# First and fourth projection blocks of attention and mLSTM transposed by DMA as 16-bit planes instead of on TensorE

**Profiler page.** How to read it: one execution, slowest core, us unless ns; L and a number is a source line. 1 busy time by engine, 2 the same in 40 slices (tenths; PEclk the granted TensorE clock), 3 DMA queues, 4 the chain that set the end, 5 groups by cost and what they waited for, 6 DMA issues and landing times.

```text
span 1557.7 us, 19048 instructions
## 1 busy us (share of the span) xinstructions
PE 1544.1 (99%) x7323; PEld 1280.6 (82%) x7323; DVE 990.4 (64%) x1227; ACT 809.5 (52%) x1016; POOL 239.8 (15%) x275
## 2 busy tenths in 40 slices
PE   8999999999999999999999999999999999999999
PEld 6788888888888888888878888888888888788887
DVE  5555566666655656466676655668956666895664
ACT  5544465455444544456756544565466446536542
POOL 2342010013420344000002442101000000100000
PEclk9999999999999999999999999999999999999999
DMA  9865664167557674664446756564524556442443
GB/s 290 258 209 169 239 212 143 59 219 235 181 197 249 196 231 144 216 209 162 162 149 202 241 175 205 194 223 162 188 83 162 191 171 247 163 166 104 163 169 128
DMA packets 235879, 290.78 MB, mean 187 GB/s; under 512 B 55037, under 2 KB 149413, under 8 KB 235808
## 3 DMA queue, kind: packets, MB, share of 16 engines
q1 hardware_dynamic: 233536, 282.81, 54.1%
q0 software_dynamic: 2128, 6.97, 1.5%
q10 hardware_dynamic: 144, 0.03, 0.0%
HBM read 277.20 MB, written 1.06 MB: 179 GB/s over the span
## 4 chain that ended last, share of the span: by engine, by line
PE 94%; DVE 2%; ACT 2%; DMA 1%; POOL 1%; issue 1%; SPq 0%; ACTq 0%; DVEq 0%; POOLq 0%
PE ACC L890 24%; PE ACC L897 24%; PE ACC L891 24%; PE ZB L1054 2%; PE ACC L1084 2%; PE ACC L1086 2%; PE ACC L1085 2%; PE TB L927 2%; PE ACC L1184 1%; PE ACC L818 1%; PE ACC L1186 1%; PE ACC L1185 1%; PE TB L915 1%; PE ACC L973 1%; PE ACC L974 1%; PE ACC L980 1%
## 5 line engine op out<-in xcount | busy, mean ns | idle before, releaser
L2135 DVE TENSOR_TENSOR WL<-RAW,WH 128x2048 fp32r<-128x2048 f32 (+2 forms) x256 | 511.0, 2036 | 204.9 <-ACT WH L1464 204.1
L890 PE MATMUL ACC<-WH,XH 128*128 128x512 f32 (+2 forms) x1272 | 492.3, 388 | 2.3 <-ACT WH L1464 2.0
L1464 ACT ACTIVATE WH<-RAW 128x2048 fp32r<-128x2048 f32 (+3 forms) x254 | 419.2, 1698 | 139.4 <-PE ACC L897 99.5
L891 PE MATMUL ACC<-WH,XL 128*128 128x512 f32 (+2 forms) x1272 | 488.7, 385 | 0.0
L897 PE MATMUL ACC<-WL,XH 128*128 128x512 f32 (+2 forms) x1272 | 335.2, 385 | 0.0
L890 PEld LDWEIGHTS ACC<-WH,XH 128*128 128x128 f32 x1272 | 239.2, 188 | 53.1 <-ACT WH L1464 2.4
L891 PEld LDWEIGHTS ACC<-WH,XL 128*128 128x128 f32 x1272 | 239.2, 188 | 46.3
L897 PEld LDWEIGHTS ACC<-WL,XH 128*128 128x128 f32 x1272 | 236.8, 188 | 47.8 <-DVE WL L2135 0.2
L1568 ACT ACTIVATE SIDE<-ACC,RX 128x256 f32<-128x256 f32 x88 | 41.1, 472 | 207.8 <-PE ACC L897 207.7
L2058 POOL COPY HID<-TURNED 128x512 uint16<-128x512 uint16 x88 | 112.7, 1325 | 165.9 <-DMA TURNED<-PLANES 165.9
L890 PE MATMUL ACC<-WH,HH 128*128 128x512 f32 x352 | 137.3, 390 | 0.0
(11 more groups left out here) (336 smaller groups left out, 1890.1 us busy)
## 6 DMA issues: line engine op xcount, KB each, us to landing
RAW<-w_in_in SPq DMA_DIRECT2D x66, 1024.0 KB, 6.7
RAW<-ffn_w_gate_in SPq DMA_DIRECT2D x42, 1024.0 KB, 5.1
RAW<-ffn_w_up_in SPq DMA_DIRECT2D x42, 1024.0 KB, 7.5
RAW<-ffn_w_down_in SPq DMA_DIRECT2D x32, 512.0 KB, 4.5
RAW<-ffn_w_down_in SPq DMA_DIRECT2D x16, 1024.0 KB, 7.2
RAW<-mlstm_w_in_in SPq DMA_DIRECT2D x16, 1024.0 KB, 6.3
RAW<-ffn_w_down_in SPq DMA_DIRECT2D x16, 768.0 KB, 6.1
RAW<-attn_w_in_in SPq DMA_DIRECT2D x12, 1024.0 KB, 7.2
```

The lines of the kernel that those rows point to most:

```text
L890: nc.tensor.matmul(bank, lh, wh[:, i, :], start=first and i == 0, stop=False)
L891: nc.tensor.matmul(bank, ll, wh[:, i, :], start=False, stop=False)
L1464: nc.scalar.activation(WH[:, slot, lo:hi], RAW[:, slot, lo:hi], ACT.Copy).then_inc(hi_ready, 1)
L2135: nc.vector.tensor_tensor(WL[:, slot, lo:hi], RAW[:, slot, lo:hi], WH[:, slot, lo:hi].bitcast(F32), ALU.subtract).then_inc(lo_ready, 1)
```

**Old kernel.**

| quantity | value |
| --- | --- |
| median of 3 runs | 1555.79 us (1555.71 to 1556.19) |
| profiled execution, its own time | 1559.47 us |
| its span | 1557.7 us |
| TensorE matmul busy | 1544.1 us (99%) |
| VectorE busy | 990.4 us (64%) |
| ScalarE busy | 809.5 us (52%) |
| GpSimd busy | 239.8 us (15%) |
| granted TensorE clock, mean | 0.999 |
| TensorE's share of the chain that ended last | 94% |

**Computes.**

```python
def _attn_mixer(xn, w_in, w_out, rel_bias):
    proj = (xn @ w_in).astype(jnp.float32)              # 256 x 3072
    qa, ka, va, qd, kd, vd = jnp.split(proj, idx, axis=-1)   # six blocks of 512 columns
    out_sb = _stick_breaking_attention(sb(qa), sb(ka), sb(va))        # 8 heads of 64
    out_dil = _dilated_attention(dl(qd), dl(kd), dl(vd), rel_bias)    # 8 heads of 64
    return concatenate([out_sb, out_dil]) @ w_out

def _mlstm_mixer(xn, w_in, b_gates, conv_w, head_g, w_out):
    proj = (xn @ w_in).astype(jnp.float32)
    qk, v, o, gates = jnp.split(proj, [2048, 3072, 4096], axis=-1)
    qk = jax.nn.silu(_causal_depthwise_conv(qk, conv_w))  # 4 taps along the 256 tokens
    q, k = jnp.split(qk, 2, axis=-1)
    ...
    hid = _mlstm(hd(q), hd(k), hd(v), i_pre, f_pre)
    ...
```

**Patch.** The first and fourth staged blocks of attention (qa, qd) and of the mLSTM are no longer transposed on TensorE. GpSimd splits ST into two 16-bit planes for each half of the columns, SyncE's queue transposes each half by DMA (two for a block, issued ahead of the loads of weight chunks 4 and 7), and GpSimd merges the planes, for attention into KT, for the mLSTM into QK. In attention VectorE scales the queries from KT into QZ in a new step "queries" at slots 33 and 81, and the keys' copy into KT waits for it. ScalarE's evacuation of the next staged block waits for the splits, not for transposes. In the mLSTM the taps, convolutions and SiLUs of all four staged blocks get other slots.

```diff
@@ attn_order
-                if j - 1 in (0, 1, 3, 4):
+                if j - 1 in (1, 4):
                     place(q + 2, "staged", j - 1)
 ...
+            for side in range(2):
+                place(2 * KD * (3 * side + 1) + 17, "queries", side)
@@ mlstm_order
+        STAGED_BY_DMA = (0, 3)
+        MERGED_TAPS = (0, 1, 4, 5)
 ...
-                    first, second, taken, last = {1: (9, 13, 17, 19), 4: (5, 10, 7, 17), 5: (5, 10, 7, 17)}.get(j, (5, 10, 7, 13))
-                    place(q + 2, "staged", j - 1)
-                    place(q + 2, "tap", n)
-                    place(q + 4, "tap", n + 1)
+                    by_dma = j - 1 in STAGED_BY_DMA
+                    tap, first, taken, tap2, second, last = (13, 15, 17, 17, 19, 20) if by_dma else (5, 8, 10, 7, 12, 15 if j == 2 else 17)
+                    if not by_dma:
+                        place(q + 2, "staged", j - 1)
+                    place(q + tap, "tap", n)
                     place(q + first, "conv", n)
                     place(q + taken, "silu", n)
+                    place(q + tap2, "tap", n + 1)
@@ SyncE
+            def turn_staged(turned):
+                for g in range(2):
+                    sp.wait_ge(staged_planes, 2 * at.turned + g + 1)
+                    sp.dma_start_transpose(turned[g][:, :, :, :].rearrange("p t b (k n) -> p (t b k) n", k=2),
+                                           STAGED_PLANES[g][:, :, :, :].rearrange("p t b f -> p (t b f)")).then_inc(staged_turned[g], 16)
+                at.turned += 1
 ...
                 for col in range(6):
+                    if col == 4:
+                        turn_staged(ATTN_TURNED)
                     load_cols(attn_w_in[layer], 0, KD, col * COLS, COLS)
                 for half in range(2):
+                    if half == 1:
+                        turn_staged(ATTN_TURNED)
                     load_cols(attn_w_out[layer], 0, KD, half * COLS, COLS)
@@ SyncE, mlstm
+                for n, j in enumerate(MLSTM_COLS):
+                    if n in (4, 7):
+                        turn_staged(MLSTM_TURNED)
                     load_cols(mlstm_w_in[0], 0, KD, j * COLS, COLS)
@@ ScalarE, attn, evacuate
-                        if tok == 0 and j:
+                        if tok == 0 and j in (1, 4):
+                            act.wait_ge(staged_planes, 2 if j == 1 else 4)
+                        elif tok == 0 and j:
                             act.wait_ge(groups_ready, g0 + ATTN_GROUP["staged", staged_before[j], 1] + 1)
@@ GpSimd
+            def turn_staged(taken_out, turned, merged_to):
+                pool.wait_ge(blocks_used, taken_out)
+                for g in range(2):
+                    for b in range(2):
+                        made = nc.gpsimd.tensor_copy(STAGED_PLANES[g][:, :, b, :], halves_of_all_st[:, :, g * GU:(g + 1) * GU, b])
+                    made.then_inc(staged_planes, 1)
+                at.turned += 1
+                to = merged_to.bitcast(U16).rearrange("p k (t n b) -> p k t n b", t=NTOK, b=2)
+                for g in range(2):
+                    pool.wait_ge(staged_turned[g], 16 * at.turned)
+                    for b in range(2):
+                        of = turned[g][:, :, b, :].rearrange("p t (k n) -> p k t n", k=2)
+                        merged = nc.gpsimd.tensor_copy(to[:, 2 * g:2 * g + 2, :, :, b], of)
+                    merged.then_inc(staged_merged, 1)
@@ GpSimd, attn
                 pool.dma_start(bias_dram, BROW[:, :]).then_inc(bias_stored, 16)
                 pool.wait_ge(bias_stored, 16)
                 pool.dma_start(BT[:, :, :], bias_by_query).then_inc(bias_ready, 16)
+                turn_staged(at.block + 2, ATTN_TURNED, KT[:, 0])
+                turn_staged(at.block + 5, ATTN_TURNED, KT[:, 1])
@@ GpSimd, mlstm
+                turn_staged(b0 + 2, MLSTM_TURNED, QK[:, 0:4])
+                turn_staged(b0 + 5, MLSTM_TURNED, QK[:, 4:8])
@@ VectorE, attn, staged
+                        if g == 0:
+                            dve.wait_ge(queries_scaled, j // 3 + 1)
                         src = TB[t % 2][:, :].rearrange("p (k n) -> p k n", k=2)
-                        if j in (0, 3):
-                            for odd in range(2):
-                                rows = slice(DH * odd, DH * odd + DH)
-                                ins = nc.vector.tensor_scalar(QZ[rows, j // 3, 4 * g + odd:4 * g + 4:2, :], src[rows, :, :], DH ** -0.5, None,
-                                                              ALU.mult)
 ...
+                        nc.vector.tensor_copy(KT[:, j // 3, 2 * g:2 * g + 2, :], src).then_inc(groups_used, 1)
+
+                def queries(side):
+                    for g in range(2):
+                        dve.wait_ge(staged_merged, 2 * side + g + 1)
+                        for odd in range(2):
+                            rows = slice(DH * odd, DH * odd + DH)
+                            ins = nc.vector.tensor_scalar(QZ[rows, side, 4 * g + odd:4 * g + 4:2, :], KT[rows, side, 2 * g:2 * g + 2, :],
+                                                          DH ** -0.5, None, ALU.mult)
+                    ins.then_inc(queries_scaled, 1)
```

More of the change, by code:

```diff
@@ L65, in __init__ @@
         self.staged = self.index = self.head_norm = self.side = self.branch = 0
-        self.hidden = 0
+        self.hidden = self.turned = 0
 def relative_bucket(dist, num_buckets=32, max_distance=2048):
@@ L198, in program @@
         o += HEADS * SEQ * 4
+        attn_spare = (o + 31) // 32 * 32
+        o = attn_spare + 2 * SEQ * 4
         assert o <= top[0]
@@ L283, in program @@
         YC = sb("YC", [P, 2, 2 * SEQ], offset=units_at)
+        STAGED_SHAPE = [P, NTOK, 2, GU]
+        STAGED_PLANES = [sb(f"SP{g}", STAGED_SHAPE, U16, offset=sbuf_at["XN"] + g * D * 4 + COLS * 4) for g in range(2)]
+        last_of_ca = (sbuf_at["CA"] + HEADS // 2 * (P + 1) * 4 + 31) // 32 * 32
+        ATTN_TURNED = [sb(f"AT{g}", STAGED_SHAPE, U16, offset=at) for g, at in enumerate((attn_spare, sbuf_at["SIDE"]))]
+        MLSTM_TURNED = [sb(f"MT{g}", STAGED_SHAPE, U16, offset=at)
+                        for g, at in enumerate((sbuf_at["KN"] + HEADS // 2 * P * 4, last_of_ca))]
+        halves_of_all_st = ST[:, :, :].bitcast(U16).rearrange("p t (f b) -> p t f b", b=2)
         DT = sb("DT", [P, 2, SEQ], offset=units_at + 2 * 2 * SEQ * 4)
@@ L398, in program @@
         hidden_lo = sem("hidden_lo")
+        staged_planes = sem("staged_planes")
+        staged_turned = [sem(f"staged_turned{g}") for g in range(2)]
+        staged_merged = sem("staged_merged")
+        staged_filtered = sem("staged_filtered")
+        queries_scaled = sem("queries_scaled")
         rope_done = sem("rope_done")
@@ L767, in mlstm @@
                     .then_inc(gate_weights, 16)
-                for j in MLSTM_COLS:
+                for n, j in enumerate(MLSTM_COLS):
+                    if n in (4, 7):
+                        turn_staged(MLSTM_TURNED)
                     load_cols(mlstm_w_in[0], 0, KD, j * COLS, COLS)
@@ L1721, in evacuate @@
                     if j in STAGED:
-                        if tok == 0 and j:
+                        if tok == 0 and j in (1, 4):
+                            act.wait_ge(staged_planes, 6 if j == 1 else 8)
+                        elif tok == 0 and j:
                             act.wait_ge(groups_ready, g0 + MLSTM_GROUP["staged", staged_before[j], 1] + 1)
@@ L1740, in first_tap @@
                 def first_tap(n):
-                    t = g0 + MLSTM_GROUP["staged", STAGED[n // 2], n % 2]
-                    act.wait_ge(groups_ready, t + 1)
+                    if n in MERGED_TAPS:
+                        act.wait_ge(staged_merged, 5 + MERGED_TAPS.index(n))
+                    else:
+                        t = g0 + MLSTM_GROUP["staged", STAGED[n // 2], n % 2]
+                        act.wait_ge(groups_ready, t + 1)
                     if n >= 2:
@@ L1746, in first_tap @@
                         i = 2 * CONVOLVED[n] + kk
-                        ins = nc.scalar.activation(YC[:, n % 2, kk * SEQ:(kk + 1) * SEQ], TB[t % 2][:, kk * SEQ:(kk + 1) * SEQ],
-                                                   ACT.Copy, scale=CW[:, i, 3:4])
+                        src = QK[:, i, :] if n in MERGED_TAPS else TB[t % 2][:, kk * SEQ:(kk + 1) * SEQ]
+                        ins = nc.scalar.activation(YC[:, n % 2, kk * SEQ:(kk + 1) * SEQ], src, ACT.Copy, scale=CW[:, i, 3:4])
                     ins.then_inc(tapped, 1)
@@ L1752, in silu @@
                     i = CONVOLVED[n]
-                    act.wait_ge(groups_used, g0 + MLSTM_GROUP["staged", STAGED[n // 2], n % 2] + 2)
+                    if n in MERGED_TAPS:
+                        act.wait_ge(staged_filtered, MERGED_TAPS.index(n) + 1)
+                    else:
+                        act.wait_ge(groups_used, g0 + MLSTM_GROUP["staged", STAGED[n // 2], n % 2] + 2)
```

(25 more changed lines are left out.)

**Estimate beforehand.** TensorE was taken as the bound, busy 99% of the span with 94% of the chain of waits; +3.8 + 0.5 - 1.1 - 2.2 = +1.0 us gave 1556.8 us, range 1552.0 to 1561.5.

**Effect.** New time over old: 1.0061, so slower.

The kernel became slower: 1566.72 us (median of 4, 1565.25 to 1567.33) against 1555.99 us beside it (median of 4), a ratio of 1.0061 with a 95% interval of 1.0049 to 1.0073: 0.6%, small but clear of the noise. The profiled span went from 1557.7 to 1565.5 us.

What follows compares the result with a forecast made beforehand.

Steps and rivals of the forecast that it cites:

- The step that failed: the mLSTM: mLSTM: GpSimd idle, consumers about a block later, so the saved transposes count in full; -2.2 us in the sum.
- The mechanism at the first attention block: First attention block: GpSimd, held by the bias table until 219.2 us, splits late; TensorE waits, first scores 3.8 us later.
- The mis-sized term: First attention block: wait for the transposes' landing, 3.8 us as in the feed-forwards, or a quarter less with quiet queues.
- slow case: First attention block: transposes queue among weight and bias loads, land some 5 us later, scores about 236 us, 1562 us; slower 0.30.
- The fourth attention block: Fourth attention block: GpSimd idle, consumers about a block later, full gain; 3.3 us together with the mLSTM.
- What TensorE saves: Four staged blocks, attention and mLSTM: eight transposes fewer each, holding TensorE 1.09 us; gain at most 4.4 us.
- 0.5 us at this place: Attention, after the late first scores: VectorE's weight remainders and the first unit's logits follow late, about 0.5 us more.

**Why the prediction was wrong.**

The forecast was 1556.8 us (1552.0 to 1561.5), no change that counts; the changed kernel took 1566.7 us. The main cause: the work taken off TensorE came back as larger waits: in attention the replacement path delivers too late for TensorE's fixed order, and in the mLSTM the later slots given to the steps behind it come too late. At attention's first scores TensorE waited 5.8 us and then worked 3.3 us at half clock; in the mLSTM its waits grew from 0.9 to 4.9 us. Attention grew by 6.2 us and the mLSTM by 3.0 us (stage lengths in the profiled executions), and nothing else grew. With the splits and merges of the first block put ahead of the 1 MB bias load attention took 123.5 us instead of 130.1 (123.9 before the change); with the mLSTM's transposes issued ahead of a weight chunk and its taps and convolutions put back to early slots, the mLSTM took 139.0 us instead of 142.2 (139.3 before). With both the kernel took 0.999 of the time before.

- **The step that failed: the mLSTM.** The forecast counted a full gain there (2.2 us) since GpSimd is idle and the consumers stand about a block later; the stage lost 3.0 us. The forecast looked at when the data would be ready, and not at what the later slots do to the rest of the chain. From the first convolution on, four convolutions of 2.7 us and two weight remainders of 2.3 us fill VectorE. The later slots let the first of them begin 13.5 instead of 16.5 us ahead of the first scores, and the fourth end 3.5 instead of 1.5 us behind their start. The landing was late too, 8 us in the queue behind a weight chunk, but with the transposes issued ahead of the chunk they landed in 2.8 us, the first convolution still began only 13.8 us ahead and the stage still took 142.0 us. One slot alone (the second tap ahead of the first SiLU) gave 1.2 us back; all slots near their old places with the early landing gave 3.0 us.

- **The mechanism at the first attention block: right, its size too small.** The forecast chained GpSimd behind the bias table, splits, landing, merges, scaling and keys, and had the first scores 2.6 to 5 us late, say 3.8; they were 5.4 us late, counted from the start of the stage. The splits took 2.27 us and not 2.5 to 3.3. The mis-sized term is the landing: 2.9 to 3.8 us from the feed-forward's average, but 4.7 us here after the last split, beside the bias load; and all four merges (3.0 us) stood behind it, where two (2.0 to 2.7 us) had been counted. Moving only the splits ahead of the bias wait changed nothing (1566.2 us, the last transpose landed 8.0 us after its issue beside the bias load); moving the bias load behind the merges as well brought landings of 2.7 to 4.0 us and a wait of 1.3 us. So the bias table did delay the block, and as long as its load ran beside the transposes GpSimd's earlier splits were worth nothing. What the hold costs without the load is not shown. The forecast's slow case (landing some 5 us later, scores at about 236 us, 1562 us) had this cause, but is not what came: the landing was about 1 us past the range, and the kernel was slower than 1562 us for the other reasons here.

- **What followed the wait was left out.** TensorE stood for 5.8 us, the granted clock dropped to 0.50, and it stayed there for 3.3 us of work: 1.7 us more. The Trainium skill, "TensorE: Matmul & The Clock Gate", Part 1, has the engine fall to half rate when it idles and return to full rate once it is busy; the trace agrees, 0.50 behind this wait and 1.0 behind it once the wait was cut to 1.3 us. The forecast had 0.5 us at this place, for weight remainders and logits that follow late.

- **The fourth attention block: right in kind.** The forecast counted 1.1 us of gain. With the first block's scores nearly in time (bias load behind the merges) attention from its first scores to its end took 90.45 us instead of 91.24, so 0.8 us.

- **What TensorE saves: too high by a quarter.** The forecast took 1.09 us for eight transposes, the length of their row in the trace. That row runs on beside the next matmul, which starts 0.85 us after the first transpose (211.72 to 212.57 us in the kernel before):

```profile
212.57 0.48 PE L1084 MATMUL ACC<-WL,XH 128*128 128x512 f32 x1
```

With the bias load behind the merges, the mLSTM's transposes ahead of the chunk, its slots put back and the clock at 1.0, TensorE's busy time fell from 123.8 to 122.0 us in attention and from 138.2 to 136.6 us in the mLSTM: 3.4 us for four blocks, not 4.4. Even so the stages were only 0.5 and 0.3 us shorter than before, since TensorE's idle time grew by 1.3 and 1.4 us: 1.3 us at attention's scores, 1.7 us in the mLSTM against some smaller waits before.

Against the forecast the mLSTM is 5.2 us of the miss (-2.2 forecast, +3.0 measured) and attention 3.0 us (+3.8 +0.5 -1.1 forecast, +6.2 measured). The other 1.7 us of the 9.9 us stand in no stage: the medians differ by more than the two profiled executions, and no trace shows where.

**What to carry to other kernels.**

A transpose on the bottleneck engine is cheap to price (by when the next instruction starts, not by the length of its row) and its replacement is a chain: price each link at its place, beside what runs there then, and not by its average in another stage. When steps are moved later in fixed lists, measure the consumer's slack along the whole chain behind the moved step (here four convolutions, a SiLU and a table load), not only until the moved data is ready. A bulk load that is needed much later should stand behind a short transfer that something waits for: here that order was worth 6.6 us of attention.

**What the runs showed of the hardware.**

- **GpSimd copies beside VectorE subtractions.** A split of 128x512 16-bit elements took 0.60 us at its shortest. Where the splits were put ahead of the bias wait, and so beside VectorE's 128x2048 subtractions of two SBUF tiles, one took up to 2.72 us, and the four 6.45 us instead of 2.27. VectorE lost too: two subtractions 5.08 us instead of 4.49, and in the changed kernel's mLSTM an 8x8 scaling went from 0.19 to 0.65 us beside the merges; TensorE waited 0.7 us for it and the next one. The Trainium skill, "SBUF — State Buffer", section "SBUF: two separate sides", says that GpSimd and VectorE share a pair of ports that one of them holds for a whole instruction, in VectorE's case also for an operation with two inputs in SBUF; the longest split, 0.60 us and most of a 2.5 us subtraction, agrees.

- **A DMA transpose among bulk loads.** A transpose of 128x1024 16-bit elements landed in 2.7 to 2.8 us at the shortest, and in the changed kernel in up to 5.7 us (attention) and 8.1 us (mLSTM) beside bulk loads. With two of them behind a weight chunk, the DMA engines were as full but moved less. Windows in the mLSTM (length; busy us and count of PE, PEld, DVE, ACT and POOL; granted clock; DMA share; GB/s):

```profile
707.00:709.00 2.00, 2.00 (x10) 1.63 (x9) 1.86 (x3) 1.94 (x5) 0.09 (x1) 1.00 1.04 393
...
711.00:713.00 2.00, 2.00 (x12) 1.53 (x11) 2.00 (x3) 0.69 (x1) 0.00 (x0) 1.00 1.04 251
713.00:715.00 2.00, 1.95 (x9) 1.28 (x7) 1.90 (x6) 0.00 (x0) 0.81 (x2) 1.00 1.22 229
```

The Trainium skill, "Advanced Engine Details and Errata", section "X-Bar Transpose (TRN2)", calls transpose DMAs as fast as regular ones; these windows, 251 and 229 GB/s against 393 shortly before, don't bear that out for transposes of this shape, though parts of weight loads may lie in them too.
